# Retention: values and scores alternate between the output projection's two banks and two idle ones

**Trace summary.** The page is one execution under the profiler, slowest core; times in us unless marked ns, Lnnn a source line. Parts: engine busy times, 40 slices in busy tenths (PEclk is TensorE's granted clock), DMA queues, the critical chain, the costliest instruction groups (busy, mean ns, idle before and its releaser), DMA issues.

```text
span 2378.7 us, 29168 instructions
## 1 busy us (share of the span) xinstructions
PE 2285.3 (96%) x10212; PEld 1846.3 (78%) x10212; DVE 1389.7 (58%) x2042; ACT 867.3 (36%) x1153; POOL 172.6 (7%) x104
## 2 busy tenths in 40 slices
PE   8999999989999989999999988999998998999998
PEld 3878877768887867877877767888886886888886
DVE  4558766579998866745646457565425545333322
ACT  4433442245553333323233234344223223443322
POOL 1000000046663000000000000000000000000000
PEclk9999999999999999999999999999999999999999
DMA  7542215423334624232332324666432332333331
GB/s 291 153 131 63 67 54 186 133 62 97 94 100 158 196 70 144 72 116 77 114 106 80 97 89 150 196 192 193 143 98 71 90 105 70 98 97 97 97 91 69
DMA packets 73664, 273.82 MB, mean 115 GB/s; under 512 B 8176, under 2 KB 8560, under 8 KB 72688
## 3 DMA queue, kind: packets, MB, share of 16 engines
q1 hardware_dynamic: 54144, 199.74, 27.3%
q10 hardware_dynamic: 19440, 72.96, 9.6%
HBM read 270.57 MB, written 2.10 MB: 115 GB/s over the span
## 4 chain that ended last, share of the span: by engine, by line
PE 90%; DVE 5%; issue 2%; ACT 1%; DMA 1%; SPq 0%; DVEq 0%; ACTq 0%; POOLq 0%; POOL 0%
PE bank L427 86%; PE bank L893 1%; DMA res<-in_x 1%; DVE rstd L475 1%; DVE rv_lo L2017 0%; PE bank L781 0%; DVE std L452 0%; PE bank L458 0%; DVE rstd L1837 0%; DVE hx_lo L483 0%; PE bank L460 0%; DVE tnorm L490 0%; DVE rt L1968 0%; PE bank L975 0%; PE bank L917 0%
## 5 line engine op out<-in xcount | busy, mean ns | idle before, releaser
L427 PE MATMUL bank<-hx_hi,w_hi 128*128 128x512 f32 x1792 | 709.5, 396 | 34.6 <-DVE hx_lo L483 33.3
L427 PE MATMUL bank<-hx_lo,w_hi 128*128 128x512 f32 x1792 | 701.4, 391 | 0.0
L427 PE MATMUL bank<-hx_hi,w_lo 128*128 128x512 f32 x1792 | 701.2, 391 | 0.0
L386 DVE TENSOR_TENSOR w_lo<-w_raw,w_hi 128x1024 fp32r<-128x1024 f32 x304 | 372.6, 1226 | 484.3 <-ACT w_hi L378 477.8
L378 ACT ACTIVATE w_hi<-w_raw 128x1024 fp32r<-128x1024 f32 x350 | 369.1, 1055 | 458.1 <-PE bank L427 392.7
L427 PEld LDWEIGHTS bank<-hx_hi,w_hi 128*128 128x128 f32 x1792 | 338.9, 189 | 111.6 <-issue 38.1
L427 PEld LDWEIGHTS bank<-hx_hi,w_lo 128*128 128x128 f32 x1792 | 338.5, 189 | 72.0
L427 PEld LDWEIGHTS bank<-hx_lo,w_hi 128*128 128x128 f32 x1792 | 338.9, 189 | 70.0 <-issue 1.2
L1897 DVE SCALAR_TENSOR_TENSOR bank<-zpad,cols,bank 128x512 f32<-128x512 f32 x352 | 233.8, 749 | 11.1 <-ACT bank L1421 11.1
L427 PE MATMUL bank<-hid_hi,w_hi 128*128 128x512 f32 x528 | 209.3, 396 | 1.5 <-POOL hid_lo L2203 1.5
L427 PE MATMUL bank<-hid_hi,w_lo 128*128 128x512 f32 x528 | 208.9, 396 | 0.0
(11 more groups left out here) (301 smaller groups left out, 2727.8 us busy)
## 6 DMA issues: line engine op xcount, KB each, us to landing
w_raw<-in_wstream SPq DMA_DIRECT2D x350, 512.0 KB, 3.6
ada_raw<-in_ada_nk ACTq DMA_DIRECT2D x128, 512.0 KB, 3.8
ada_w<-in_ada_kn SPq DMA_DIRECT2D x5, 1024.0 KB, 13.5
dec<-in_dec ACTq DMA_DIRECT2D x4, 960.0 KB, 4.8
ada_w<-in_ada_kn SPq DMA_DIRECT2D x6, 512.0 KB, 7.1
out_x<-out_tok SPq DMA_DIRECT2D x4, 512.0 KB, 4.0
res<-in_x SPq DMA_DIRECT2D x2, 768.0 KB, 15.9
crow<-in_crow SPq DMA_DIRECT2D x3, 512.0 KB, 8.6
```

The source lines that it names most:

```text
L386: nc.vector.tensor_tensor(w_lo[nb.at % RING][:], w_raw[nb.at % RAW][:], w_hi[nb.at % RING][:].bitcast(F32), ALU.subtract).then_inc(lo_read ...
L427: ins = nc.tensor.matmul(out_ap, s, m, start=first and at == 0, stop=last and at == n - 1)
```

**Timings so far.**

| | before |
|---|---|
| time, median of 3 runs | 2379.22 us (2379.14 to 2380.61) |
| profiled execution: its time, its span | 2380.47 us, 2378.7 us |
| granted TensorE clock, mean | 0.99 |
| TensorE matmuls busy | 2285.3 us (96%) |
| VectorE busy | 1389.7 us (58%) |
| ScalarE busy | 867.3 us (36%) |
| GpSimd busy | 172.6 us (7%) |
| moved by DMA | 273.82 MB, 115 GB/s in the mean |

**Computes.**

```python
qx, kx, vx, gx = jnp.split(ax @ w_qkvg, [D, 2 * D, 4 * D], axis=-1)
qx = rope_2d(heads(qx, RET_QK_DIM), row, col)
kx = rope_2d(heads(kx, RET_QK_DIM), row, col) * scale
vx = heads(vx, RET_V_DIM)
...
scores = jnp.einsum('bhid,bhjd->bhij', qc, kc) * decay_mat[None]
intra = jnp.einsum('bhij,bhje->bhie', scores, vc)
...
o = o * lax.rsqrt(jnp.mean(o * o, axis=-1, keepdims=True) + EPS)
return (jax.nn.silu(g) * o) @ w_o
```

**Patch.** Two banks, `bank[4]` and `bn`, become `spare`. In the first head the values keep `by` for their first two tiles, and the scores go in twos to `spare`, `by`, `spare`. In the other heads the values take `spare` for their first two tiles, and the scores go to `by`, `spare`, `by`. The waits of TensorE follow: for `y_free` ahead of the values in the first head alone, in the other heads ahead of the scores; for the first two `rv_l` ahead of the third and the fourth score instead of the first and the second; and for `y_free` within the scores only from the fifth on. In the first head the scores also wait for the two early gates to have been read. ScalarE and VectorE read the new banks in the same order as before.

```diff
-        rbanks = [by[0], by[1], bx[0], bx[1], bw[0], bw[1]]
+        spare = [bank[4], bn]
+        def value_banks(i):
+            return (by if i is None else spare) + [bx[0], bx[1], bw[0], bw[1]]
+        def score_banks(i):
+            return (spare + by + spare) if i is None else (by + spare + by)
...
                 pe.wait_ge(x_free, before(jx + 2, i, 10))
-                pe.wait_ge(y_free, before(jy + oy + 2, i, 16))
+                if i is None:
+                    pe.wait_ge(y_free, before(jy + oy + 2, i, 16))
                 pe.wait_ge(rot_p, per_head(i, 2, 2))
-                values_pe(pe, value_block(i, 0).at, rbanks, i, 16)
+                values_pe(pe, value_block(i, 0).at, value_banks(i), i, 16)
+                if i is None:
+                    pe.wait_ge(early_gate, 2)
+                else:
+                    pe.wait_ge(y_free, before(jy + oy + 2, i, 16))
                 pe.wait_ge(rot_l, per_head(i, 4, 4))
-                for s in range(KEYS):
-                    if s < 2:
-                        pe.wait_ge(rv_l, per_head(i, KEYS, s + 1))
-                    dst = take_y(pe, jy + oy + 2 + s, i, 16)
+                for s, dst in enumerate(score_banks(i)):
+                    if s in (2, 3):
+                        pe.wait_ge(rv_l, per_head(i, KEYS, s - 1))
+                    if s >= 4:
+                        pe.wait_ge(y_free, before(jy + oy + s - 1, i, 16))
...
-                    nc.scalar.activation(rv_hi[:, t, :], rbanks[t][:], ACT.Copy).then_inc(rv_h, 1)
+                    nc.scalar.activation(rv_hi[:, t, :], value_banks(i)[t][:], ACT.Copy).then_inc(rv_h, 1)
...
-                    nc.vector.tensor_tensor(rv_lo[:, t, :], rbanks[t][:], rv_hi[:, t, :].bitcast(F32), ALU.subtract)\
+                    nc.vector.tensor_tensor(rv_lo[:, t, :], value_banks(i)[t][:], rv_hi[:, t, :].bitcast(F32), ALU.subtract)\
...
-                    nc.vector.tensor_tensor(rt[s % 2][:], by[s % 2][:], dec[:, w:w + L], ALU.mult).then_inc(y_free, 1)
+                    nc.vector.tensor_tensor(rt[s % 2][:], score_banks(i)[s][:], dec[:, w:w + L], ALU.mult).then_inc(y_free, 1)
```

**Outcome.** Faster: a run takes 0.69% less time than it did.

The changed kernel takes 2366.26 us (median of 4 runs, 2364.74 to 2367.10) against 2379.91 us before (4 runs). The ratio of the runs is 0.9931 with a 95% interval of 0.9916 to 0.9947 (the two medians alone give 0.9943): 0.5 to 0.8% faster.

The account below looks back on a forecast made before the run. TensorE, busy 96% of the span, was taken as the bound; 13.3 us idle, 2.3 us start-to-start extra and perhaps 0.1 us refilling per wait made 16 to 17 us saved, so 2363.0 us, range 2360.5 to 2368.

Parts of the forecast that it names:

- Who had to wait for whom: Retention heads: TensorE pauses only for missing operands or a result bank; two more banks remove 15 such waits.
- three kinds of pause: In the heads: first score awaits a subtraction (1.46 us idle), middle scores a decay product (4.5 us), later values the residual.
- VectorE's chain just avoids a new wait: Scores: first decay product ends near 5.1 us after the values, four scores last 5.5 us, so the fifth avoids waiting.
- The size of the pauses: Four heads: idle plus the extra around each wait, 16 to 17 us to be saved.
- The idle of the list: Retention heads: four groups of TensorE waits, 4.5 + 3.0 + 3.8 + 2.0 = 13.3 us in 15 waits.
- the cost around each wait: Beyond listed idle: 0.15 us more per wait from start to start, 2.3 us in all, and perhaps 0.1 us each refilling.
- Nothing behind gives it back: After the heads: no gain is lost, as weights are split three blocks ahead and TensorE bounds later stages too.
- The way to a slower end: Retention's 520 us: without pauses the granted clock falls; 5% there costs 26 us, giving 2389; slower had chance 0.02.

**Why the prediction was right, and where it missed.**

**The cause.** The kernel became 13.65 us faster (2379.91 to 2366.26 us), because TensorE, which bounds the retention stage, no longer pauses in it for a bank or for VectorE: 13.3 us of idle time in 15 waits went, and counted from start to start the four heads became 17.7 us shorter, of which 3.0 us were lost again behind them to a lower clock. Busy times stayed the same on every engine.

**Who had to wait for whom** was said rightly. The prediction named three kinds of pause: ahead of the first score, in the middle of the scores, and ahead of the values of heads two to four. All are gone from the trace. With only the values' wait put back the heads lost 3.6 us, with only the wait ahead of the first score put back 6.9 us, close to the 3.4 and 6.8 us that the traces before and after the change show for these places. Nothing absorbed them.

**That VectorE's chain just avoids a new wait** was right: the prediction had the first decay product end about 5.1 us behind the values and the fifth score 5.5 us behind them; measured from the last value product's modelled end, 1326.98 us, it was 4.9 and 5.3 us in the last head. The subtractions began 0.67 us behind the values, where the prediction took 0.8 without a row for it. That room exists only because of four banks for the scores. With the values in the other pair but the scores in two banks, the third score came 4.97 us after ScalarE's first copy, as before the change (4.96 us), and the scores' gain was lost: that kernel took 2381.76 us, where the kernel before took 2384.77 us on the same chip (2380.7 to 2387.9). So letting the first score start early is worth nothing by itself; the early start pays only when the third score does not have to wait for the first one's product either. The four banks do pay without the early start: with only the first score's wait put back, no wait came in the middle of the scores. The pauses looked like separate lines in the list of waits, but two of the three kinds were one chain seen at two places.

**The size of the pauses** was a little low: 16 to 17 us were forecast, 17.7 us went. The idle of the list was right (13.3 us); the cost around each wait, taken as 0.25 us (0.15 from one gap, 0.1 by estimate), was (17.67 - 13.3) / 15 = 0.29 us. The prediction's own terms add up to 17.1 us (13.3 + 2.3 + 1.5), but its 2363 us takes only 16.2 off the 2379.2 us before.

**"Nothing behind gives it back"** is the step that failed. The lead was 18.3 us when the last head's output projection began and 15.3 us behind the norm that follows. Over these two stretches the granted clock was 0.57 and 0.53 after the change, and 0.74 and 0.76 before it in stretches around the same work. The prediction looked only for waits there, and for none on the clock outside retention. The loss is not simply the price of running retention without pauses: with everything made some 6 us later by added matmuls upstream, and no pause put back, 3.2 us returned and the clock there was 0.86 and 0.62. Nor does it always go away when pauses come back: with only the values' wait or only the first score's wait put back, nothing returned, and with the scores in two banks 2.3 us did. Each of these readings is from one profiled execution, and executions of one and the same kernel differ by more than the 3 us: of 14 runs of the kernel before, six took 2380.7 to 2381.8 us at a mean clock of 0.989 or 0.990, and eight took 2384.7 to 2387.9 us at 0.985 to 0.988. Why the clock falls at one moment and not at another stays open, and so does whether the change itself brings the loss.

**The way to a slower end** that the prediction named, a clock that falls within retention for lack of pauses, did not come: the granted clock from 880 to 1375 us is 1.00 before and after.

So the forecast of 2363 us was 3.3 us too low, and the measured time inside its range: the heads gave 1.5 us more than the 16.2 us of the forecast, the clock behind retention took 3.0 us, 0.6 us more went later, and 0.7 us of lead was there before the heads. That makes the 14.7 us by which the two spans differ. The rest is the difference between executions: the profiled pair differs by 14.6 us, the medians by 13.65, and the median of the kernel before rose from 2379.22 to 2379.91 us with a fourth run. That the range held although one step failed is in part luck: the pauses, sized too low, made up for half of what the clock took.

**What to carry to other kernels.**

Before giving a waiting engine one more buffer, follow its waits as one chain: if the next step waits for the same slow engine, the freed time only moves into the next wait, and it takes enough buffers to carry the fast engine past the slow one's whole backlog (here four score tiles, 5.5 us, against subtractions and one product, 4.9 us). Count a pause of TensorE as its listed idle and about 0.3 us more. And line up two traces by the same instruction, place by place: totals showed 14.7 us, and only the leads told that it was 17.7 gained and 3 lost elsewhere.

**What the runs showed of the hardware.**

The granted clock fell behind quite short pauses, and not each time: after waits of 2.26 or 2.27 us TensorE went from 0.23 to 0.43 us for each matmul in three heads of the kernel with two score banks, and after 2.27 us in its fourth head it did not (0.84, 0.84, 0.84 and 1.00 in the windows). Between one of these waits and the next, it paused only for 0.32 us and for 0.11 us. Before the change, pauses of 1.5, 0.5 and 0.6 us in the same places left the clock at 1.00. The two steps fit the two levels of the clock, 1.2 and 2.4 GHz, that the Trainium skill gives in "TensorE: Matmul & The Clock Gate", section "Part 1: The HAM clock gate", set by how busy TensorE has been of late. The 0.23 and 0.43 us agree with two levels; what TensorE did of late does not tell the fourth head from the other three in these traces. The practical side: where the clock fell, two waits joined into one longer wait cost more than their sum, 4.2 to 4.3 us for a head's scores in three heads, and 3.4 us, no more than the separate waits, in the head where it did not.
